# A hybrid encoder layer on eight cores: the 1025th query by stationary values, the last projection in pieces of 512, 320 and 192 tokens, another order of the preparation banks, cross-attention's fillers one place up

## The chip, the cores and the metric

The kernel runs as one program on the eight cores of one Trainium2 chip. The metric is device time in microseconds (us) of the slowest core, as the median of several executions. A profile shows one execution, on its slowest core. Engines are called PE (matrix), ACT (scalar), DVE (vector), POOL (gpsimd) and SP (sync, here an issuer of transfers).

## What is computed

One layer, on 4 sequences of 2048 tokens of width 2048. The part that matters here, cut from the reference:

```python
z = h @ w_in                                  # h = rms_norm(x)
q, q_pe, k_nope, k_pe, v = ...                # latent branch (MLA), 8 heads, 128 + 64 wide
y_a = softmax(q k^T + q_pe k_pe^T) v @ w_o_mla
a   = softmax(dq0 dk0^T) - lam * softmax(dq1 dk1^T)   # differential branch, 8 heads, 2 x 64 wide
y_b = rms_norm(a @ dv) * (1 - lam_init) @ w_o_diff
x  += (sigmoid(gate_a) * y_a + sigmoid(gate_b) * y_b) @ w_out
x  += cross_attention(rms_norm(x), rms_norm(mem))     # 4 heads, 256 memory tokens
u   = depthwise_conv(rms_norm(x) @ w_up)              # width 3 along the tokens
x  += (silu(gate(u)) * val(u)) @ w_down
out = rms_norm(x)
```

The width-3 convolution needs one token of the neighbouring half.

## The kernel before

Two cores share a sequence. Each owns 1024 query tokens and sees all 2048 keys. Since the convolution needs the neighbour's first token, each core carries 1025 query tokens up to the up-projection (`Q = 1025`); the last one is the neighbour's query. Tokens lie along the free axis, features along the 128 partitions.

Stages on PE, in order: projections of x (to 414 us), attention (414 to 954 us), gates and output projections (to 1304 us), `w_out` (to 1416 us), cross-attention (to 1486 us), and the feed-forward part in four quarters, each an up-projection of 11 blocks and a down-projection (`down_part`).

**Attention** goes through 576 units (`UNITS`), 72 for a head: 48 of the differential branch ("d"), in three query groups of 384, 384 and 257 (`QA`), 16 key blocks each, and 24 of the latent branch ("m"), in the same groups, 8 pairs of key blocks each. For a unit, PE computes scores (`s_unit`, L610, or L618 and L620) into one of two pairs of PSUM banks, ACT takes the exponential (`exp_unit`, L999) into `pT`, one of four buffers, and PE multiplies by the values (`pv_unit`, L637). There `pT` is the stationary operand, in chunks of up to 128 queries, and the value block, with a column of ones for the denominator, is the moving one (129 columns). A group has three chunks: 3x128, or 3x86 for the group of 257. PE's order is scores of unit u+2, side work of unit u, values of unit u.

The side work prepares the latent branch of the same head: `qp`, `qn`, `kn`, `vm` and `turn` (rotation), at the places in the table `PLACES`, one row for even and one for odd heads. It also holds the turning of finished outputs (`turned`, L596) back to features on partitions. It all shares banks 6 and 7. `fill_bank` alternates between the two, and skips one that is only partly filled; `claim` waits until DVE has read the bank's last content. DVE takes its steps in the same order as PE: so the copy of `kn` (L1361) stands behind the three rotation steps of `turn`, if `turn` stands ahead of the last part of `kn`. The steps "rest" and "fin" of the differential branch (difference, sum of squares, root on ACT) come 5 and 11 units after a group's last one, "turned" 14 after.

**Cross-attention** has 12 steps (3 groups of 342 tokens, 4 heads). In a step PE puts a filler between scores and values: in the first 8 the query projection of the next group (`q_part`, 16 matmuls), in the last 4 two pairs of output tiles (`xo_pair`). The remaining 16 pairs follow. DVE adds each pair to x (`xo_add`).

**The end.** In quarters 0 to 2 the down-projection takes 3 groups of 342, 342 and 341 tokens for each of the 16 output blocks, 11 matmuls each. In the last it takes groups of 384, 384 and 256 tokens (`QL`), one after the other. DVE adds each result to x, ACT squares it, PE sums 16 squares with a matrix of ones (`row_sums`, L798), ACT makes the reciprocal root (L971, L974), and DVE (11 blocks, L1558, with the gain) and POOL (5 blocks, L1694) multiply. SP stores in four pieces.

POOL issues the weight loads in order, each behind the matmuls that free its slot. L1153 is a helper for all of DVE's `tensor_tensor`.

## Time and profile before

| | us |
|---|---|
| median of 3 runs (2437.87 to 2739.06) | 2438.29 |
| the profiled execution, whole | 2437.27 |
| its span, slowest core | 2435.6 |
| PE busy | 2371.5 (97% of the span) |
| PE's share of the chain that ended last | 94% |
| DVE busy | 1223.4 |
| ACT busy | 991.5 |
| POOL busy | 141.8 |
| attention stage, from the first exponential to the last | 414.4 to 951.9 |
| granted PE clock, mean of the slowest core | 0.995 |

The span is from the first to the last instruction of a core; the whole execution has 1.7 us more. The eight cores' spans are 2431.8 to 2435.6 us. A busy PE is not PE at its peak: a matmul's duration includes its way through the array, so the distance between the starts of two matmuls is the number to count with.

### The profile page before, as it was taken

How to read it: one execution, taken by the hardware profiler on the slowest of the kernel's cores; microseconds unless marked ns; L12 is line 12 of the kernel's file. 1: busy time of each engine (PE TensorE's matmuls, PEld its weight loads, DVE VectorE, ACT ScalarE, POOL GpSimd, SP SyncE). 2: the span in 40 equal slices, each digit the busy share in tenths (PEclk: the TensorE clock that was granted, in tenths of full speed). 3: DMA queues.
4: the chain of work that ended last, by engine and by line, in shares of the span. 5: the costliest groups of instructions: out<-in, count | busy, mean ns of one | idle time of the engine just before them, and what ended most of it. 6: DMA issues, size and time to landing. Idle time of an engine off the chain costs nothing.

```text
span 2435.6 us, 45363 instructions; the slowest of 8 cores (2431.8 to 2435.6 us)
## 1 busy us (share of the span) xinstructions
PE 2371.5 (97%) x17989; PEld 1582.3 (65%) x18040; DVE 1223.4 (50%) x2137; ACT 991.5 (41%) x1453; POOL 141.8 (6%) x235
## 2 busy tenths in 40 slices
PE   6999998999999999999999999999999999999997
PEld 2444465777777777666666666666666666666665
DVE  5745574445444443353333335763466356536655
ACT  3525674787878875121112347220122022102233
POOL 1000020000000000000000000000000000000002
PEclk9999999999999999999999999999999999999999
DMA  9513212000001003465557531444444344454443
GB/s 241 139 33 57 48 36 46 10 8 10 8 14 28 4 6 54 87 113 90 115 109 160 101 53 27 79 78 79 70 77 85 67 77 74 84 94 77 73 80 139
DMA packets 39373, 172.17 MB, mean 71 GB/s; under 512 B 3840, under 2 KB 10880, under 8 KB 30976
## 3 DMA queue, kind: packets, MB, share of 16 engines
q0 software_dynamic: 30240, 138.49, 32.9%
q1 hardware_dynamic: 8928, 30.78, 3.8%
q8 instruction: 149, 2.44, 0.4%
q14 instruction: 56, 0.46, 0.1%
HBM read 293.05 MB, written 8.39 MB: 124 GB/s over the span
## 4 chain that ended last, share of the span: by engine, by line
PE 94%; DMA 2%; ACT 1%; DVE 1%; issue 1%; POOL 0%; DVEq 0%; ACTq 0%; POOLq 0%
PE ps L817 25%; PE ps L829 13%; PE ps L695 9%; PE ps L489 7%; PE ps L637 7%; PE ps L714 5%; PE ps L702 5%; PE ps L450 4%; PE ps L610 4%; PE ps L618 2%; PE ps L620 2%; PE ps L420 2%; DMA xst<-xkv 2%; PE ps L582 1%; PE ps L726 1%; PE ps L757 1%
## 5 line engine op out<-in xcount | busy, mean ns | idle before, releaser
L817 PE MATMUL ps<-h,wslg 128*128 128x342 bf16 (+1 forms) x4224 | 615.8, 308 | 0.0
L817 PEld LDWEIGHTS ps<-h,wslg 128*128 128x128 bf16 x4224 | 409.8, 97 | 205.0
L999 ACT ACTIVATE pT<-ps 128x768 bf16<-128x768 f32 (+1 forms) x576 | 419.7, 741 | 98.4 <-PE ps L610 42.1
L1121 ACT ACTIVATE cbuf<-ubuf,cst 128x1025 f32<-128x1025 f32 x88 | 109.3, 1242 | 550.5 <-DVE ubuf L1153 550.5
L829 PE MATMUL ps<-aT,wslg 128*128 128x342 bf16 (+3 forms) x1848 | 270.0, 308 | 0.0
L829 PEld LDWEIGHTS ps<-aT,wslg 128*128 128x128 bf16 x1848 | 179.1, 97 | 89.7
L695 PE MATMUL ps<-hA,wslg 128*128 128x342 bf16 (+1 forms) x1440 | 224.2, 308 | 0.0
L637 PE MATMUL ps<-dv,pT 128*128 128x129 bf16 (+1 forms) x2304 | 195.2, 220 | 1.6
L695 PEld LDWEIGHTS ps<-hA,wslg 128*128 128x128 bf16 x1440 | 139.6, 97 | 69.4
L610 PE MATMUL ps<-dqm,dk 128*128 128x384 bf16 (+1 forms) x768 | 175.4, 310 | 8.4 <-DVE cqn L1332 3.8
L637 PEld LDWEIGHTS ps<-dv,pT 128*128 128x128 bf16 (+1 forms) x2304 | 161.7, 105 | 31.8 <-issue 3.1
L1582 DVE SCALAR_TENSOR_TENSOR cbuf<-ubuf,cst,cbuf 128x1025 f32<-128x1025 f32 x88 | 113.3, 1287 | 128.0 <-ACT cbuf L1121 128.0
L1153 DVE TENSOR_TENSOR ubuf<-ps,n_rstd 128x342 f32<-128x342 f32 (+1 forms) x264 | 126.4, 508 | 100.5 <-PE ps L817 88.7
L1690 POOL DMA_DIRECT2D wslg<-wflat x154 | 81.6, 531 | 1364.2 <-PE ps L817 630.9
L1051 ACT ACTIVATE sg<-sg 128x342 f32<-128x342 f32 (+1 forms) x96 | 46.9, 488 | 263.9 <-DVE sg L1153 263.9
L863 ACT ACTIVATE ropet<-ps 32x512 f32<-32x512 f32 (+2 forms) x240 | 127.7, 532 | 52.3 <-PE ps L489 47.6
L1153 DVE TENSOR_TENSOR xb<-ps,xb 128x342 f32<-128x342 f32 (+4 forms) x132 | 72.1, 547 | 131.6 <-PE ps L829 95.8
L1153 DVE TENSOR_TENSOR xa<-ps,xa 128x342 f32<-128x342 f32 (+4 forms) x132 | 70.5, 545 | 125.3 <-PE ps L829 86.1
L489 PE MATMUL ps<-hA,wsl 128*128 128x512 bf16 (+2 forms) x667 | 119.5, 338 | 0.3
L702 PE MATMUL ps<-dqm,wslg 128*128 128x342 bf16 x720 | 119.4, 308 | 0.0
L1585 DVE SCALAR_TENSOR_TENSOR cbuf<-ubuf,cst,cbuf 128x1025 f32<-128x1025 f32 x88 | 113.2, 1287 | 9.5 <-DVE cbuf L1582 0.5
L620 PE MATMUL ps<-qp,kpe 128*128 128x384 bf16 (+1 forms) x384 | 114.9, 308 | 0.0
(240 smaller groups left out, 2746.1 us busy)
## 6 DMA issues: line engine op xcount, KB each, us to landing
wslg<-wflat POOLq DMA_DIRECT2D x103, 512.0 KB, 5.5
wslg<-wflat POOLq DMA_DIRECT2D x23, 1024.0 KB, 12.7
wslg<-wflat POOLq DMA_DIRECT2D x28, 704.0 KB, 7.2
wsl<-wflat POOLq DMA_DIRECT2D x11, 1024.0 KB, 10.3
xst<-xkv SPq DMA_DIRECT2D x10, 1024.0 KB, 6.6
xst<-xkv POOLq DMA_DIRECT2D x6, 1024.0 KB, 27.9
xa<-xq SPq DMA_DIRECT2D x2, 2050.0 KB, 17.7
xb<-xq SPq DMA_DIRECT2D x2, 2050.0 KB, 15.9
```

What stands on the lines that cost most here:

```text
L489: m = pe.matmul(ps[0:rows, b, 0:n], lhsT=wv[:, kc, w0:w0 + rows], rhs=src(kc, c0, n), start=kc == 0, stop=kc == KC - 1)
L610: m = pe.matmul(ps[:, b, 0:n], lhsT=dk[:, h, p * 128:(p + 1) * 128], rhs=dqm[:, h, a, c0:c0 + n], start=True, stop=True)
L620: m = pe.matmul(ps[:, b, 0:n], lhsT=kpe[:, kc * 128:(kc + 1) * 128], rhs=qp[h % 2][:, c0:c0 + n], start=False, stop=True)
L637: m = pe.matmul(ps[0:qn_, b, ci * 130:ci * 130 + 129], lhsT=pT[:, u % 4, a, q0:q0 + qn_], rhs=value, start=kc == 0 and ci == 0, stop=kc == ...
L695: m = pe.matmul(ps[:, b, 0:n], lhsT=wvg[:, kc, cs], rhs=hq[:, kc, c0:c0 + n], start=kc == 0, stop=kc == KC - 1)
L702: m = pe.matmul(ps[:, b, 0:n], lhsT=wvo[:, kc, cs], rhs=src[:, kc, c0:c0 + n], start=kc == 0, stop=kc == 7)
L714: m = pe.matmul(ps[:, b, 0:n], lhsT=wv[:, kc, j % 2 * 128:j % 2 * 128 + 128], rhs=mt[:, kc, c0:c0 + n], start=kc == 0, stop=kc == KC - 1)
L817: m = pe.matmul(ps[:, b, 0:n], lhsT=wv[:, kc, :], rhs=h3[:, kc, c0:c0 + n], start=kc == 0, stop=kc == KC - 1)
L829: m = pe.matmul(ps[:, b, 0:n], lhsT=wv[:, kc, j % 2 * 128:j % 2 * 128 + 128], rhs=aT[:, kc, c0:c0 + n], start=kc == 0, stop=kc == CPQ - 1)
L863: a = act.activation(out=t[p ^ 32:(p ^ 32) + 32, r % 2, 768:768 + n], in_=ps[p:p + 32, b, 0:n], func=AF.Copy)
L999: act.activation(out=pT[:, u % 4, :, 0:n], in_=ps[:, u % 2 * 2:u % 2 * 2 + 2, 0:n], func=AF.Exp, scale=float(64.0 ** -0.5 if kind == "d" e ...
L1153: v.tensor_tensor(out=out, in0=in0, in1=in1, op=op).then_inc(DVE.sem, DVE.up(*event))
```

## The change

1. The third query group of attention has two chunks of 128 queries. The 1025th query (column 256 of the group, `HALO`) is multiplied with the value block as the stationary operand and one column of `pT` as the moving one (two in the differential branch, one for each softmax). Its denominators come from a matmul of ones with a small tile `ph`, into which POOL copies the column (128x2) of each unit but the last; the exponential that reuses that `pT` buffer waits for the copy. DVE finishes it in separate small operations.
2. `fill_bank` takes, of banks 6 and 7, the one whose last filling ended longest ago. `PLACES` moves several parts up by a unit; the even heads' first `turn` goes behind the last part of `kn` 0. The "turned" step of a differential head's second group comes 18 units after it, not 14.
3. In cross-attention one `q_part` of the second group is ahead of the first step, in bank 3; each later filler is one step up, and five steps hold output pairs, so that 14 pairs follow.
4. Quarters 0 to 2 of the down-projection take 1024 tokens in 2 groups of 512; the last takes groups of 512, 320 and 192. Each square is summed in its own matmul, put behind the third call after its own. ACT applies the gain to all 16 blocks, DVE multiplies 2 or 4 blocks in one operation (with the root broadcast over the blocks), POOL none.

```diff
-QL = [(0, 384), (384, 384), (768, 256)]
+QD = [(0, 512), (512, 512)]
+QL = [(0, 512), (512, 320), (832, 192)]
...
-    return [(0, 128), (128, 128), (256, 128)] if g < 2 else [(0, 86), (86, 86), (171, 86)]
+    return [(0, 128), (128, 128), (256, 128)][:3 if g < 2 else 2]
...
-    [("qp", 0, (0, 0)), ("qn", 0, (0, 1)), ("kn", 0, (2, 3, 4, 6)), ("turn", 0, (5,)), ("kn", 1, (7, 8, 9, 10)),
+    [("qp", 0, (0, 0)), ("qn", 0, (0, 1)), ("kn", 0, (2, 3, 4, 5)), ("turn", 0, (6,)), ("kn", 1, (6, 7, 8, 9)),
...
-            side[u + 14].append(("turned", "d", h, g))
+            side[u + (18 if g == 1 else 14)].append(("turned", "d", h, g))
...
-                fill_turn[0] += 1
-                if 6 + fill_turn[0] % 2 in unfinished:
-                    fill_turn[0] += 1
-                return claim(6 + fill_turn[0] % 2)
+                return claim(next(b for b in released if b not in unfinished))
+
+            def release(b):
+
+                released.remove(b)
+                released.append(b)
...
+                    if g == 2 and kind == "m":
+                        m = pe.matmul(ps[:, b, 260:261], lhsT=vm[:, kc, 0:128], rhs=pT[:, u % 4, a, HALO:HALO + 1],
+                                      start=False, stop=kc == 15, skip_group_check=True)
+                    if g == 2 and kind == "d" and a == 0:
+                        m = pe.matmul(ps[:, b, 260:262], lhsT=dv[:, p, h, 0:128], rhs=pT[:, u % 4, :, HALO],
+                                      start=False, stop=kc == 15, skip_group_check=True)
...
                 if u > 3:
                     aw.wait_ge(MM.sem, MM.at("pv", u - 4))
+                    if UNITS[u - 4][2] == 2 and UNITS[u - 4][3] < last_part(UNITS[u - 4][0]):
+                        aw.wait_ge(POOL.sem, POOL.at("halo", u - 4))
...
+                    ow.wait_ge(POOL.sem, POOL.at(*copied[0]))
+                    copied[0] = ("halo", u)
+                    ow.wait_ge(ACT.sem, ACT.at("exp", u))
+                    pool.tensor_copy(out=ph[:, 0 if kind == "d" else 1, 2 * p:2 * p + 2],
+                                     in_=pT[:, u % 4, :, HALO]).then_inc(POOL.sem, POOL.up("halo", u))
...
+            bank_of["qx", 1, 0] = claim(3)
+            q_part(1, 0, range(KC))
...
-                    if g < 2:
-                        bank_of["qx", g + 1, h] = claim(4 + h)
-                        q_part(g + 1, h, range(KC))
+                    if i < 7:
+                        qg, qh = divmod(i + 5, 4)
+                        bank_of["qx", qg, qh] = claim(4 + i % 4)
+                        q_part(qg, qh, range(KC))
...
+                    if qd == 3:
+                        for call in calls[0 if at_call == 5 else at_call - 3:at_call - 2]:
+                            square_sum(*call)
...
-                    if qd == 3 and g and j > 4:
-                        final(g - 1, j - 5)
-            for j in range(11):
-                final(2, j)
+                    if qd == 3 and g and 6 <= j < 14:
+                        final(g - 1, 2 * j - 12, 2)
+            for j in range(0, KC, 4):
+                final(2, j, 4)
```

The order of PE's instructions in the third query group of the first head, differential branch, with few places of side work (L610 and L629 are the scores, L637 and L656 the values, L582 and L604 are `vm`, L662 is the new product). Before:

```order
L610 MATMUL ps<-dqm,dk 128x257 x2
L582 MATMUL ps<-wslm,ckvn 128x128 x4
L637 MATMUL ps<-dv,pT 86x129 x6
L610 MATMUL ps<-dqm,dk 128x257 x2
L564 MATMUL ps<-qpa,cmat 128x257
L637 MATMUL ps<-dv,pT 86x129 x6
```

After:

```order
L629 MATMUL ps<-dqm,dk 128x257 x2
L656 MATMUL ps<-dv,pT 128x129 x2
L662 MATMUL ps<-pT,dv 128x2
L656 MATMUL ps<-dv,pT 128x129 x2
L629 MATMUL ps<-dqm,dk 128x257 x2
L604 MATMUL ps<-wslm,ckvn 128x128 x4
```

Six products of 129 columns became four and one of two columns.

PE's order around the first `turn` of an even head (L564 and L586 are `turn`, L572 and L594 are `kn`). Before:

```order
L564 MATMUL ps<-qpa,cmat 128x384
L637 MATMUL ps<-dv,pT 128x129 x6
L610 MATMUL ps<-dqm,dk 128x384 x2
L572 MATMUL ps<-ckvn,wslm 128x512
L637 MATMUL ps<-dv,pT 128x129 x6
L610 MATMUL ps<-dqm,dk 128x384 x2
L572 MATMUL ps<-ckvn,wslm 128x512
```

After:

```order
L594 MATMUL ps<-ckvn,wslm 128x512
L656 MATMUL ps<-dv,pT 128x129 x6
L629 MATMUL ps<-dqm,dk 128x384 x2
L586 MATMUL ps<-qpa,cmat 128x384
L594 MATMUL ps<-ckvn,wslm 128x512
L656 MATMUL ps<-dv,pT 128x129 x6
```

`turn` stood a unit ahead of the last part of `kn` 0, and stands a unit behind it, directly ahead of the first part of `kn` 1.

DVE's order at the end of the program (the last group's remaining additions, then the last multiplications). Before:

```order
L1558 SCALAR_TENSOR_TENSOR xb<-xb,cst,n_rstd 128x384
L1153 TENSOR_TENSOR xb<-ps,xb 128x256
L1558 SCALAR_TENSOR_TENSOR xb<-xb,cst,n_rstd 128x384
L1558 SCALAR_TENSOR_TENSOR xa<-xa,cst,n_rstd 128x256 x8
L1558 SCALAR_TENSOR_TENSOR xb<-xb,cst,n_rstd 128x256 x3
```

After:

```order
L1231 TENSOR_TENSOR xb<-ps,xb 128x192
L1231 TENSOR_TENSOR xb<-xb,n_rstd 128x2x320
L1231 TENSOR_TENSOR xb<-ps,xb 128x192 x2
L1231 TENSOR_TENSOR xa<-xa,n_rstd 128x4x192 x2
L1231 TENSOR_TENSOR xb<-xb,n_rstd 128x4x192 x2
```

Behind the last addition there were eleven operations of 256 columns, and now four of 768.

## Rows read from the trace of the kernel before

**Rows 1.** Part 5 of the page: one line of matmuls, and its weight loads.

```profile
L817 PE MATMUL ps<-h,wslg 128*128 128x342 bf16 (+1 forms) x4224 | 615.8, 308 | 0.0
L817 PEld LDWEIGHTS ps<-h,wslg 128*128 128x128 bf16 x4224 | 409.8, 97 | 205.0
```

**Rows 2.** Groups by form: busy us, mean ns of one, idle before.

```profile
L999 ACT ACTIVATE pT<-ps 128x514 bf16<-128x514 f32 x192 | 113.0, 604 | 28.8 <-PE ps L610 13.4 <-PE ps L620 11.2 <-PE ps L564 0.5
...
L489 PE MATMUL ps<-hA,wsl 128*128 128x512 bf16 x283 | 63.5, 379 | 0.3
...
L1153 DVE TENSOR_TENSOR acc<-acc,x_sq 128x1024 f32<-128x1024 f32 x28 | 34.2, 1221 | 1.2
L1153 DVE TENSOR_TENSOR xb<-ps,xb 128x342 f32<-128x342 f32 x64 | 33.0, 515 | 72.3 <-PE ps L829 52.5 <-PE ps L714 19.8
...
L829 PE MATMUL ps<-aT,wslg 128*128 128x256 bf16 x88 | 9.8, 272 | 0.0
```

**Rows 3.** Windows: stretch, length, busy us (and count) of each engine.

```profile
684.70:701.10 16.40, 15.02 (x154) 10.70 (x154) 6.26 (x13) 13.14 (x17) 0.00 (x0) 1.00 0.01 2
716.80:731.00 14.20, 13.31 (x182) 11.98 (x179) 9.57 (x25) 10.07 (x21) 2.13 (x4) 1.00 0.41 60
...
784.00:795.90 11.90, 11.51 (x153) 10.36 (x154) 6.52 (x18) 9.59 (x19) 1.06 (x2) 1.00 0.23 35
812.20:818.50 6.30, 6.30 (x85) 5.91 (x83) 1.61 (x5) 4.83 (x9) 0.00 (x0) 1.00 0.01 3
```

**Rows 4.** Timeline of PE, units without side work: start, length.

```profile
789.54 0.38 PE L610 MATMUL ps<-dqm,dk 128*128 128x257 bf16 x2
...
790.77 0.38 PE L610 MATMUL ps<-dqm,dk 128*128 128x257 bf16 x2
```

**Rows 5.** Timeline of all engines around 828 us.

```profile
826.27 1.14 DVE L1153 TENSOR_TENSOR qp<-qpt 64x384 bf16<-64x384 f32 x2
...
827.44 0.69 DVE L1361 CAST kn<-ps 128x512 bf16<-128x512 f32 x1
...
828.28 0.38 PE L572 MATMUL ps<-ckvn,wslm 128*128 128x512 bf16 x1 [1.23 <-DVE kn L1361]
```

**Rows 6.** Waits of PE in the attention stage, longest first.

```profile
PE ps L572 <- DVE kn L1361: 6.5, 8, 1.2
...
PE ps L596 <- DVE od L1407: 2.3, 4, 0.6
```

**Rows 7.** Timeline of PE: the three short turning matmuls.

```profile
758.21 0.28 PE L596 MATMUL ps<-cmat,om 86*128 86x86 bf16 x3
```

**Rows 8.** Groups of POOL by form.

```profile
L1694 POOL TENSOR_TENSOR xb<-xb,n_rstd 128x256 f32<-128x256 f32 x5 | 3.9, 814 | 12.0 <-ACT n_rstd L974 12.0
...
L181 POOL MEMSET const-bfloat16-1.0<- 128x1 bf16 x1 | 0.1, 112 | 0.0
```

**Rows 9.** Timeline, start of cross-attention.

```profile
1427.88 0.45 PE L769 MATMUL ps<-qx,kx 128*128 128x342 bf16 x2 [2.46 <-DVE qx L1153]
```

**Rows 10.** Chain of waits in order of time, cross-attention's last part.

```profile
1469.20 17.18 PE ps L757 x112
```

**Rows 11.** Timeline of the end, last output group.

```profile
2420.90 0.42 DVE L1153 TENSOR_TENSOR xb<-ps,xb 128x256 f32<-128x256 f32 x1 [0.25 <-PE ps L829]
...
2423.72 0.95 DVE L1558 SCALAR_TENSOR_TENSOR xa<-xa,cst,n_rstd 128x256 f32<-128x256 f32 x1 [1.87 <-ACT n_rstd L974]
```

**Rows 12.** Transfers to the output: count, KB each, median us to landing.

```profile
outT<-xb SPq DMA_DIRECT2D x1, 640.0 KB, 4.4
...
outT<-xb SPq DMA_DIRECT2D x1, 384.0 KB, 3.0
```

**Rows 13.** Groups from 2423 us on: DVE's last multiplications.

```profile
L1558 DVE SCALAR_TENSOR_TENSOR xa<-xa,cst,n_rstd 128x256 f32<-128x256 f32 x8 | 5.4, 746 | 1.9 <-ACT n_rstd L974 1.9
...
L1558 DVE SCALAR_TENSOR_TENSOR xb<-xb,cst,n_rstd 128x256 f32<-128x256 f32 x3 | 1.3, 473 | 0.0
```

**Rows 14.** Timeline, SP's last issues.

```profile
2430.40 0.95 SPq L1734 DMA_DIRECT2D outT<-xb  x2
```

More of the change, by code:

```diff
@@ L653, in _ @@
                         turned(*what)
+                    elif step == "halo_sum":
+                        halo_sum()
                 pv_unit(u)
@@ L788, in _ @@
                     emptied[3] = (ACT, ("xinv_ln", g, h))
-            for g in range(1, 3):
-                for jp in range(8):
-                    xo_pair(g, jp)
+            for pair in range(10, 24):
+                xo_pair(*divmod(pair, 8))
             def row_sums(nm, g, b, sq, n, squared):
@@ L800, in row_sums, with square_sum @@
                 emptied[b] = (ACT, (nm, "ln", g))
+            def square_sum(j, g):
+                n = QL[g][1]
+                if j == 0:
+                    bank_of["n8", g] = claim(6 + g % 2)
+                pw.wait_ge(ACT.sem, ACT.at("n8", "sq", g, j))
+                m = pe.matmul(ps[:, bank_of["n8", g], 0:n], lhsT=ones[:, :], rhs=sq8[g % 2][:, j, 0:n], start=j == 0,
+                              stop=j == KC - 1)
+                if j == KC - 1:
+                    m.then_inc(MM.sem, MM.up("n8", "sum", g))
+                    emptied[bank_of["n8", g]] = (ACT, ("n8", "ln", g))
             for qd in range(NQ):
@@ new lines, in o_diff @@
+                after("d_part", h, g, nc_ - 1)
+                for ci in range(nc_):
+                    v.scalar_tensor_tensor(out=do[:, 0, ci, 0:128], in0=do[:, 0, ci, 0:128], scalar=dinv[:, 0, ci:ci + 1],
+                                           in1=do[:, 1, ci, 0:128], op0=ALU.mult,
+                                           op1=ALU.add).then_inc(DVE.sem, DVE.up("d_diff", h, g, ci))
+                if g == 2:
+                    after("halo_part", h)
+                    v.scalar_tensor_tensor(out=dh[:, h:h + 1], in0=do[:, 0, 2, 0:1], scalar=hden[:, 0:1], in1=hden[:, 1:2],
+                                           op0=ALU.mult, op1=ALU.add).then_inc(DVE.sem, DVE.up("halo_diff", h))
@@ L1446, in _ @@
                         fin(*what)
-                    else:
+                    elif step == "halo_sq":
+                        after("halo_diff", 7)
+                        tt(hsq[:, :], dh[:, :], dh[:, :], ALU.mult, "halo_sq")
+                    elif step == "halo_fin":
+                        halo_fin()
+                    elif step == "turned":
                         turned(*what)
@@ L1690, in _ @@
                 pool.dma_start(out=tile[:, s, 0:nk * n], in_=src).then_inc(w.sem, w.up(*name))
-            for g, (c0, n) in enumerate(QL):
-                ow.wait_ge(ACT.sem, ACT.at("n8", "rstd", g))
-                for j in range(11, KC):
-                    pool.tensor_tensor(out=xr(j, c0, n), in0=xr(j, c0, n), in1=n8_rstd[:, c0:c0 + n],
-                                       op=ALU.mult).then_inc(POOL.sem, POOL.up("final", g, j))
         @block.sync
```

235 lines of the change are left out of this document (154 added, 81 removed), and 10 rows, old and new, of the table PLACES.

## The prediction

> **What bounds the kernel now.** I read the shares first. PE is busy for 97% of the span and holds 94% of the chain that ended last, so what counts is PE's own work plus the places where it waits. Then the distance between matmuls. 4224 matmuls of the up-projection take 615.8 us, 145.8 ns each, while one is shown as 308 [rows 1]: of a shown duration some 162 ns is the way through the array. From 342 to 512 columns the duration grows from 308 to 379 ns [rows 1, 2], 0.417 ns a column. So a matmul costs 0.417 ns a column plus 3.3 ns: 57 ns for 129 columns, 110 for 257, 217 for 512, and 137 and 83 for the new 320 and 192; the row of 256 columns, 272 ns less 162, fits [rows 2].
>
> Next the windows of attention [rows 3]. Group 0 of an even head takes 16.4 us with PE busy 15.0; group 2 takes 14.2 in an even and 11.9 in an odd head; the latent branch's group 2 is all PE, 6.30 of 6.30. And the loop: in units of group 2 without side work, scores start at 789.54 and, two units later, at 790.77 [rows 4]: 1.23 us for two, 0.615 each, while their PE work is 2 x 110 + 6 x 57 = 560 ns. The ring is scores 0.38 [rows 4], exponential 0.604 [rows 2], and the remaining 0.25 for the two signals, PE to ACT and back; it serves every second unit because there are two pairs of score banks. So in these units neither PE nor ACT is the bound, the round trip is.
>
> **The change, part by part.** The sum is made against the profiled execution, 2437.3 us, which is 1.0 below the median.
>
> *Third query group.* A differential unit loses 2 x 57 ns and gains a two-column matmul, a latent one loses 2 x 57 and gains two one-column ones. No row shows so short a matmul. From below it is nothing (an added instruction can't give time back), from above it is the 57 ns of the one it replaces; three matmuls of 86 columns stand in 0.28 us [rows 7], less 0.22 for one that is 0.03 to 0.04 each, so I take 35 ns. PE work then is 480 ns in a differential and 4 x 110 + 4 x 57 + 70 = 740 ns in a latent unit. The exponential also gets a wait for POOL. What that costs when the copy is long done lies between nothing and one of the two signals, 0.12; I take 0.05. The ring becomes 1.28 us for two differential units, and for latent ones, whose scores take 0.22 more, 1.50.
>
> Differential group 2, by pairs of units, each the greater of ring and PE work. Side work in the even head after the change: the first pair has 16 `vm` matmuls and all of `qp`, 2.3 us; the second `qn`, 1.4; one has `vm` and `turn`, 1.3; five are ring, 6.4. That is 11.4, and by the same count before 12.1, with 14.2 measured: 2.1 us are stalls. The wait of the turning for `od` [rows 6], 2.3 us in four, goes, as the turning moves to a place 4 units later; I take 0.7 a head, and leave the other 1.4, the root steps on ACT above all. After: 12.8, 1.4 less. Odd head: 11.0 by count before, 11.9 measured; after, 2.1 + 1.25 + 6 x 1.28 = 11.0 again: **nothing**, since the ring has taken all that PE gives back. Latent group 2: 8 x 0.75 = 6.0 instead of 6.3. The turning that moves adds 0.17 to the latent group 0, and DVE's shorter copy of `do` (260 columns for 390) takes about as much off.
>
> *Banks and places.* PE waited 6.5 us for the copy of `kn`, 8 times [rows 6]: four of 1.2, in even heads, the others in odd ones. The rows around 828 us show the even case: DVE does the rotation's sums for 1.14 us, then the copy for 0.69, and PE stands 1.23 [rows 5]. Now `kn` 0 is filled before `turn`, so its copy goes first. PE comes back to the bank after values, scores and `turn`, about 1.05 us; copy and signals take 1.25. So 0.2 stays and about 1.2 goes: the new order still takes this bank a unit after it was filled, and it is the place of `turn` that helps. In odd heads the bank taken is the turning's, read earlier; 0.3 goes. The rest of the moves within group 1 is none.
>
> Attention: even heads 1.2 + 1.4 + 0.3 = 2.9, odd ones 0.3 + 0 + 0.3 = 0.6, four of each: **14.0 us less**.
>
> *Cross-attention.* PE waits 2.46 us before the first step, for the norm's root and what follows it [rows 9]. The moved `q_part` is 16 x 146 ns = 2.33 and lies inside that wait. The twelve steps keep their length, because the one step that loses a projection gains two pairs, 16 matmuls too. Behind them stand 14 pairs instead of 16; these go at DVE's pace, 112 matmuls in 17.18 us [rows 10], 1.23 a pair. So 2.4 less; nothing, if ACT's squares for the next norm end the stage instead; 2.6 at most. POOL and SP issue nothing there that is moved past.
>
> *Down-projection, quarters 0 to 2.* 528 times, 1025 columns and 3 fixed parts become 1024 and 2: 3.7 ns, 2.0 us in all. The last quarter has as many columns and matmuls as before. The weight loads lie under the matmuls as now.
>
> The Trainium skill ("TensorE: Matmul & The Clock Gate", section "LDWEIGHTS (loading the stationary operand)") gives a load P/1.2 ns, 107 ns for 128 columns. By that the 83 ns matmuls would wait for their loads, 24 ns x 176 = 4.2 us more, and so would the one-column products. The trace has values matmuls every 57 ns with a 128-column load each, so by it loads don't set the distance down to 57 ns; below that no row speaks.
>
> *The end.* All squares now are summed between the calls: PE does 16 x (217 + 137) + 13 x 83 ns = 6.7 us of it before its last call, before 16 x 2 x 163 ns = 5.2; so 1.5 later. From the last addition's start (2420.90) to the first last multiplication (2423.72) [rows 11] it is 2.8 us with 16 sums between; with one sum behind a 192-column addition and square I count 2.2, so 0.6 less. Eleven multiplications take 5.4 + 1.3 = 6.7 us; those beside POOL's take 746 ns in the mean, the last three, alone, 473 [rows 13]. Four of 768 columns, alone: from 515 ns at 342 and 1221 at 1024 columns [rows 2] 0.96 each, 3.8: 2.9 less. From SP's last pair of issues to the span's end are 5.2 us (2430.40 [rows 14] to 2435.6), with 640 KB last; now one issue of 393 KB, which lands in 3.0 and not 4.4 [rows 12]: 1.6 less. Together 3.6 less. The middle groups: DVE has 0.28 + 0.74 us a call against PE's 0.99, so it falls back by little. ACT has a square and a gain, about 0.9. If either were slower by 0.1 a call, 1.5 us would come back.
>
> Sum: 14.0 + 2.4 + 2.0 + 3.6 = 22.0. The profiled execution would be 2415.3, the median **2416 us**.
>
> **The rivals.**
> - *The ring takes it all.* Attention's stalls are replaced by others: DVE has more small operations in the queue ahead of copies, ACT one more wait, and `kn` 1 still asks for the bank filled last. For it: odd heads' group 2 is at the ring already [rows 3, 4]. Against: the waits that go have names and sizes [rows 6]. Attention then gives 2 to 7 us: 2423 to 2429.
> - *More of the stalls go.* PE's removed work in attention is 128 x (114 - 35) + 64 x (114 - 70) ns = 12.9 us, and the waits of rows 6 are 8.8. If both went in full, 21.7: 2408; with the ring in the way I can't see more than 2405.
> - *POOL sets the pace* (the other side). Each copy waits for the one before and for its exponential. POOL's rows are 0.11 us for one element and 0.81 for 256 columns with two inputs [rows 8]; a copy of two elements is near the first. At 0.3 to 0.4 with its waits it hides under 0.64 a unit. From about 0.65 it decides. 22 copies a head stand against about 12 + 6 us of units, so at c us each the price is 8 x (22c - 18): at 1.1 us a copy 50 us on top of the forecast, 2466. The point where the whole is slower than before is about 0.95.
> - *Loads set the distance of the narrow matmuls.* A load is shown as 97 ns [rows 1], and only its overlap hides it. If the 192-column matmuls came every 97 and not 83 ns, the last quarter would be 176 x 14 ns = 2.5 us longer; short ones at 57 take 8 x 16 x 22 ns = 2.8 us back in latent units: 2421. Against: values matmuls of 129 columns come every 57 ns with a full load each. The Trainium skill's figure above is this rival in a sharper form.
>
> **Chances.** Forecast (2411 to 2421): 0.55. The ring: 0.22. More stalls go: 0.14. Loads: 0.05. POOL: 0.04. The range that leaves out 2 in 10 is 2407 to 2429. Faster by over 2% (below 2389.5) would need twice all that I see; 2% is also about what a measurement of this kernel can tell from no change. Slower by over 2% (above 2487) needs POOL at 1.2 us or more.
>
> **What would show it.** Windows of the changed kernel: group 2 of an odd head at 11.9, of an even one at 12.8, latent group 2 at 6.0, group 0 of an even head at 15.2. PE's waits: `kn` from 6.5 to 1 or 2 us, `od` gone. POOL's copies under 0.4 us, with no wait of ACT for POOL. In cross-attention the wait of 2.46 under 0.3. From the last call's last matmul to the span's end about 10 us, now 14.8. It would be wrong if scores and exponentials turned a ring shorter than 1.23 us, which would free the odd heads too, or if POOL appeared among ACT's waits.

## The result, and the profile after

| | before | changed |
|---|---|---|
| median, us | 2438.0 (3 executions, 2437.87 to 2438.29) | 2416.76 (4 executions, 2415.97 to 2417.84) |
| ratio | | 0.9913, 95% interval 0.9902 to 0.9925 |
| profiled execution: time, span | 2437.3, 2435.6 | 2416.83, 2414.7 |

The prediction was 2416 with a range of 2407 to 2429. Forecast were 22.0 us less than the 2438.29 known then; measured are 21.2 less, 0.9%, and the interval of the ratio lies below 1. Executions that took over 1.5% longer, in which some cores were granted a lower clock for long stretches, are left out here and below.

The sum was made stage by stage, so it is read stage by stage. I took the stages from the first and last start of a kind of instruction, on all eight cores of each profile, and give the median of the cores (last quarter: of the cores named):

| stage | before | changed | difference | forecast |
|---|---|---|---|---|
| attention (first to last exponential) | 536.3 | 521.5 | -14.8 | -14.0 |
| from there to the first up-projection | 537.7 | 534.8 | -2.9 | -2.4 |
| from there to the last quarter's down-projection | 850.0 | 847.8 | -2.2 | -2.0 |
| last quarter's down-projection, cores 4 to 7 | 81.7 | 84.0 | +2.3 | +1.5 |
| the same, cores 0 to 3 | 81.7 | 86.5 | +4.8 | +1.5 |
| behind the start of its last matmul | 15.1 | 10.3 | -4.7 | -5.1 |

Ahead of attention stands a stage that the change leaves alone: 413.3 us before, 412.3 after, with 411.7 to 414.5 on single cores. That is why spans differ by a little more or less than the table's sum.

First the windows that answer to [rows 3]: group 0 of an even head, group 2 of an even and of an odd head, group 2 of the latent branch, on core 1, the slowest of this profile (start and end, length, busy us and count of PE, its loads, DVE, ACT, POOL; then granted clock, DMA share, GB/s).

```profile
675.40:690.70 15.30, 15.10 (x156) 10.64 (x153) 6.23 (x15) 13.06 (x17) 0.00 (x0) 1.00 0.01 2
706.20:718.90 12.70, 11.98 (x166) 10.57 (x163) 8.88 (x24) 9.84 (x20) 3.44 (x16) 1.00 0.01 1
770.80:783.10 12.30, 10.93 (x140) 9.09 (x138) 5.87 (x18) 9.32 (x19) 3.64 (x16) 1.00 0.01 3
799.30:805.30 6.00, 6.00 (x85) 5.49 (x82) 1.61 (x5) 4.81 (x8) 1.30 (x7) 1.00 0.01 3
```

Group 0 lost 1.1 us, the even head's group 2 1.5 and the latent one 0.3. The odd head's group 2 lost nothing: PE's busy time there fell from 11.51 to 10.93 us, and the length went from 11.9 to 12.3. That is the ring of the prediction, the round trip of scores and exponential that sets the pace of units without side work. In PE's timeline of the same head (start, length), answering to [rows 4], units without side work now repeat every 1.28 us for two, where it was 1.23:

```profile
777.28 0.38 PE L629 MATMUL ps<-dqm,dk 128*128 128x257 bf16 x2 [0.40 <-ACT pT L1061]
...
778.56 0.38 PE L629 MATMUL ps<-dqm,dk 128*128 128x257 bf16 x2 [0.16 <-ACT pT L1061]
778.78 0.28 PE L656 MATMUL ps<-dv,pT 128*128 128x129 bf16 x2
778.89 0.17 PE L662 MATMUL ps<-pT,dv 128*128 128x2 bf16 x1
778.92 0.27 PE L656 MATMUL ps<-dv,pT 128*128 128x129 bf16 x2
```

The last three rows price the two-column matmul: it starts at 778.89 and the next one at 778.92, so it takes some 30 ns with its full weight load; I had taken 35, worked out from [rows 7]. (The shown 0.17 us is the way through the array.)

PE's waits in attention, answering to [rows 6] (total us, times, longest):

```profile
PE ps L629 <- ACT pT L1061: 5.7, 20, 0.4
PE ps L629 <- DVE cqn L1410: 3.8, 1, 3.8
PE ps L637 <- ACT pT L1061: 2.1, 9, 0.4
PE ps L616 <- DVE dqm L1524: 1.2, 1, 1.2
```

The 6.5 us for `kn` and the 2.3 for `od` are gone altogether. POOL's copies are short, as I had said; but ACT's list has an entry that I had said would not be there. In order, POOL's group, ACT's wait, one of the copies, and the exponential four units later, which names POOL:

```profile
L1764 POOL COPY ph<-pT 128x2 bf16<-128x2 bf16 x176 | 34.3, 195 | 478.4 <-ACT pT L1061 258.7 <-PE ps L629 219.3 <-POOL ph L1764 0.4
```

```profile
ACT pT L1061 <- POOL ph L1764: 3.2, 8, 0.5
```

```profile
774.42 0.18 POOL L1764 COPY ph<-pT 128x2 bf16<-128x2 bf16 x1 [1.46 <-ACT pT L1061]
```

```profile
776.53 0.60 ACT L1061 ACTIVATE pT<-ps 128x514 bf16<-128x514 f32 x1 [0.43 <-POOL ph L1764]
```

The copy had ended at 774.60, 1.9 us before the exponential began, and the copies behind the other seven had ended 1.9 to 2.4 us before too. So ACT did not stand idle for POOL: the list names one of several signals, and another one ended these waits.

At the end, answering to [rows 11, 13, 14]: four multiplications of 768 columns at 0.95 us each, as estimated (0.96). From the first of them to the span's end it is 7.7 us, where it was 11.9: 4.2 less, and the forecast had 4.5.

```profile
2406.97 1.83 DVE L1231 TENSOR_TENSOR xa<-xa,n_rstd 128x768 f32<-128x768 f32 x2 [1.92 <-ACT n_rstd L1034]
...
2408.72 1.82 DVE L1231 TENSOR_TENSOR xb<-xb,n_rstd 128x768 f32<-128x768 f32 x2
2409.74 1.27 SPq L1864 DMA_DIRECT2D outT<-xb  x2
```

What did not fit is the last quarter on PE. Windows of core 1, and the last two of core 4, in the same profile (the seventh figure, ahead of the last two, is the granted clock):

```profile
2373.00:2382.00 9.00, 9.00 (x68) 6.41 (x66) 8.94 (x12) 5.58 (x12) 0.00 (x0) 1.00 0.62 233
2382.00:2390.00 8.00, 8.00 (x63) 6.25 (x61) 4.13 (x7) 4.84 (x11) 0.00 (x0) 0.81 0.70 265
2390.00:2400.00 10.00, 10.00 (x109) 9.95 (x107) 5.87 (x13) 7.69 (x20) 0.00 (x0) 0.87 0.13 47
```

```profile
2382.00:2390.00 8.00, 8.00 (x91) 7.49 (x90) 2.92 (x8) 6.14 (x15) 0.00 (x0) 1.00 0.38 144
2390.00:2400.00 10.00, 9.80 (x117) 9.46 (x115) 8.72 (x18) 7.90 (x21) 0.00 (x0) 1.00 0.61 210
```

Cores 0 to 3 were granted 0.81, between the two levels of 1.2 and 2.4 GHz, from 2381 or 2382 us on for 15 us; cores 4 to 7 kept 1.00. It costs 2.5 us (86.5 against 84.0). The other 0.8 over the forecast may be a wait in the first calls. PE's waits from 2300 us to the end, core 5:

```profile
PE ps L853 <- ACT sq8a L1212: 1.4, 2, 0.7
```

One of the two is at 2333 us, where PE comes to sum three squares of the first calls; the other belongs to the last sum.

So the questions for the experiments: is the clock's stretch due to the new last quarter; are the three parts of attention worth what each was given; is the cross part; and what makes the ring 1.28.

### The profile page after: what moved, and what is told of

Read it like the earlier page. It is cut to its first block, busy times and chain, and to the rows that moved or that the text cites. A ratio compares the mean times of both kernels' runs of the same rounds, so it can differ in the third digit from the quotient of the medians.

```text
span 2414.7 us, 44815 instructions; the slowest of 8 cores (2409.5 to 2414.7 us)
## 1 busy us (share of the span) xinstructions
PE 2361.5 (98%) x17401; PEld 1515.6 (63%) x17401; DVE 1207.9 (50%) x2103; ACT 1008.6 (42%) x1488; POOL 161.9 (7%) x396
## 4 chain that ended last, share of the span: by engine, by line
PE 95%; ACT 1%; DMA 1%; DVE 1%; issue 1%; POOL 0%; DVEq 0%; ACTq 0%; POOLq 0%
PE ps L874 25%; PE ps L886 13%; PE ps L738 9%; PE ps L509 7%; PE ps L656 7%; PE ps L757 5%; PE ps L745 5%; PE ps L470 5%; PE ps L629 4%; PE ps L637 2%; PE ps L639 2%; PE ps L440 2%; PE ps L594 1%; PE ps L769 1%; PE ps L802 1%; PE ps L530 1%
## 5 line engine op out<-in xcount | busy, mean ns | idle before, releaser
L886 PE MATMUL ps<-aT,wslg 128*128 128x512 bf16 (+2 forms) x1320 | 271.1, 365 | 0.0
L886 PEld LDWEIGHTS ps<-aT,wslg 128*128 128x128 bf16 x1320 | 127.6, 97 | 139.3
L629 PE MATMUL ps<-dqm,dk 128*128 128x384 bf16 (+1 forms) x768 | 175.1, 310 | 12.6 <-ACT pT L1061 5.7
L656 PE MATMUL ps<-dv,pT 128*128 128x129 bf16 x2048 | 182.8, 220 | 0.0
L656 PEld LDWEIGHTS ps<-dv,pT 128*128 128x128 bf16 x2048 | 145.0, 98 | 31.4 <-issue 0.7
L1231 DVE TENSOR_TENSOR xb<-ps,xb 128x512 f32<-128x512 f32 (+6 forms) x108 | 68.2, 632 | 134.7 <-PE ps L886 98.4
L1231 DVE TENSOR_TENSOR xa<-ps,xa 128x512 f32<-128x512 f32 (+6 forms) x108 | 66.6, 630 | 129.6 <-PE ps L886 91.0
L637 PE MATMUL ps<-qn,kn 128*128 128x384 bf16 (+1 forms) x384 | 114.6, 308 | 2.3 <-ACT pT L1061 2.1
## 6 DMA issues: line engine op xcount, KB each, us to landing
wsl<-wflat POOLq DMA_DIRECT2D x11, 1024.0 KB, 10.3
```

What stands on the lines that cost most here:

```text
L629: m = pe.matmul(ps[:, b, 0:n], lhsT=dk[:, h, p * 128:(p + 1) * 128], rhs=dqm[:, h, a, c0:c0 + n], start=True, stop=True)
L637: pe.matmul(ps[:, b, 0:n], lhsT=kn[:, kc * 128:(kc + 1) * 128], rhs=qn[:, c0:c0 + n], start=True, stop=False)
L656: m = pe.matmul(ps[:, b, ci * 130:ci * 130 + 129], lhsT=pT[:, u % 4, a, q0:q0 + qn_], rhs=value, start=kc == 0 and ci == 0, stop=kc == 15, ...
L886: m = pe.matmul(ps[:, b, 0:n], lhsT=wv[:, kc, j % 2 * 128:j % 2 * 128 + 128], rhs=aT[:, kc, c0:c0 + n], start=kc == 0, stop=kc == CPQ - 1)
L1231: v.tensor_tensor(out=out, in0=in0, in1=in1, op=op).then_inc(DVE.sem, DVE.up(*event))
```

## The experiments

Each is the changed kernel with one edit. Stage lengths are medians over the eight cores of its profile, as in the table. Times are compared with 2416.7 us, the median of the changed kernel's seven executions (2415.1 to 2417.8).

### The last quarter's pieces

```diff
-QL = [(0, 512), (512, 320), (832, 192)]
+QL = [(0, 384), (384, 384), (768, 256)]
```

> The changed kernel with one line other: the last quarter of the down-projection goes by 384, 384 and 256 tokens as before, with the new sums, gains and multiplications kept. In the profile of the changed kernel the granted clock of the cores 0 to 3 falls to 0.81 for 15.1 us from 2381 us on, inside the 320-column group and 9 us after the first stores of the first group began; cores 4 to 7 stay at 1.00. Theory A, the narrow groups bring the clock down (many starts and weight loads a microsecond): no stretch at 0.81 on any core, the last quarter on PE 3 us shorter, the work behind its last matmul 1.8 us longer (multiplications of 1024 instead of 768 columns, four times 0.26 us; the last store 524 instead of 393 KB, 0.7 us), together 2415.6 us. Theory B, the clock falls because the first stores and DVE's wide multiplications of a finished group run beside a full PE: the stretch is there again, some 15 us long, but starts earlier, after the first group of 384 tokens (about 2365 us), and the time is 2418.6 us. Theory C, the clock of die 0 fell in that one execution by chance: no stretch here, and the median of the changed kernel would itself be too low to hold such a loss.

Measured: 2418.3 us (median of 2417.4, 2418.3 and 2418.8). The time alone is that of theory B. The profile is of a longer execution of this kernel, in which every core is granted 0.81 for 1960 to 2150 us, by pairs of neighbouring cores. It begins at 733 or 770 us on four of the cores, and ends at 2141 or 2181 us on the other four. Through the last quarter, cores 0, 1, 6 and 7 had 0.81, and cores 2 to 5 had 1.00. Windows of core 0 and of core 2 in that quarter:

```profile
2635.00:2735.00 100.00, 99.68 (x567) 61.26 (x565) 42.03 (x67) 52.78 (x98) 1.59 (x3) 0.81 0.28 78
```

```profile
2657.00:2741.00 84.00, 83.20 (x572) 55.19 (x570) 42.05 (x67) 52.59 (x99) 1.58 (x3) 1.00 0.33 93
```

So the same level comes without the narrow groups, and begins and ends far from the first stores of the last quarter. On cores 2 to 5 the quarter takes 84.2 us, and 12.1 to 12.5 behind the start of its last matmul, 2 us more than in the changed kernel. That is where the extra 1.6 us of the time can come from, without any stretch.

The second had `QL = [(0, 512), (512, 256), (768, 256)]`.

> The changed kernel with its last quarter by 512, 256 and 256 tokens: the first group's stores and multiplications stand where they stand in the changed kernel, the matmuls behind them have 256 columns (110 ns at full clock) instead of 320 and 192. Theory A (narrow groups): the 192-column matmuls are gone, but 256 is narrower than 320, so the stretch at 0.81 begins at the same time or is there only in part; Theory B (stores and wide multiplications beside a full PE): the stretch begins again at 2381 to 2382 us on cores 0 to 3, and the time is that of the changed kernel plus the 1.8 us that the wider last group costs behind the last matmul, 2418.6 us. If no clock falls: 2415.6 us.

Measured: 2416.9 us (median of 2416.8, 2416.9, 2417.9), and a profile with 1.00 on all cores through the quarter. It took 83.9 us, and 12.3 behind the start of its last matmul: 2.0 more than in the changed kernel, where I had said 1.8. So in the stage the narrow last group is worth its 2 us. In whole times, 2416.9 against 2416.7, they don't show: the slowest core counts, and single executions differ by as much.

Then the changed kernel itself again:

> The changed kernel itself once more. Its first profile has a stretch of 15.1 us at a granted clock of 0.81 on cores 0 to 3 inside the last quarter of the down-projection, and that quarter took 86.5 us there against 84.0 on cores 4 to 7; two kernels with the same last quarter (other parts undone) showed no such stretch and 84.0 us on every core. If the stretch is chance, the quarter is 84.0 us on all cores here, and the core that has it pays 2.5 us; the median stays within 2414.5 to 2417. If the last quarter of this kernel brings it on, it is there again from 2381 us on.

Measured: 2416.2 us (median of 2415.1, 2416.2, 2417.1), and no stretch: 84.0 us on every core. Eight profiles of kernels with this very last quarter (this one and seven of those below), 64 cores, show none. A window of core 1 of this run, where core 1 of the first profile had 63 matmuls in the same 8 us:

```profile
2382.00:2390.00 8.00, 8.00 (x82) 6.98 (x81) 3.98 (x8) 5.62 (x14) 0.00 (x0) 1.00 0.61 228
```

So theory C holds for the stretch: it belonged to that execution. What set it off is open. The Trainium skill ("TensorE: Matmul & The Clock Gate", section "Seeing it yourself") has a clock of 13/16, which is 0.81, that a whole die takes once three of its cores run dense matmuls, and that holds while the load lasts. The level agrees. The rest doesn't: in the changed kernel's first profile all eight cores ran matmuls for 900 us at 1.00 before it, and it ended after 15 us under the same load; in the profile of the first experiment two cores of a die had 0.81 while the other two had 1.00.

The wait of 0.8 us was tried by itself:

```diff
-                        for call in calls[0 if at_call == 5 else at_call - 3:at_call - 2]:
+                        for call in {5: calls[0:1], 6: calls[1:3], 7: calls[3:5]}.get(at_call, calls[at_call - 3:at_call - 2]):
```

> The changed kernel with the sums of the first five calls of the last quarter spread: one after the sixth call, two after each of the next two, where the changed kernel has three at once. There PE waits 0.67 us for ScalarE, which has a square and a gain to do for each call (0.61 and 0.73 us) and five calls end nearly together. If that wait is the part of the last quarter's length that the prediction missed, the quarter goes from 84.0 to 83.2 us and the time falls by 0.7; if it only moves behind the next call, nothing changes. A comparison of whole times can hardly tell 0.7 us, the quarter's length in the profile can.

Measured: the quarter is 83.15 us, 0.84 less, and that on every core. Of PE's two waits one is left (again core 5, the same stretch):

```profile
PE ps L853 <- ACT sq8a L1212: 0.7, 1, 0.7
```

So this was the 0.8 over the forecast. The time is 2414.6 us (2413.0, 2414.6, 2415.6), lower by 2.1, of which the quarter explains 0.8; the rest is inside the spread.

### Attention by parts

The banks undone, the table `PLACES` as before, and the turning put back:

```diff
-            side[u + (18 if g == 1 else 14)].append(("turned", "d", h, g))
+            side[u + 14].append(("turned", "d", h, g))
...
-                return claim(next(b for b in released if b not in unfinished))
+                fill_turn[0] += 1
+                if 6 + fill_turn[0] % 2 in unfinished:
+                    fill_turn[0] += 1
+                return claim(6 + fill_turn[0] % 2)
```

> The changed kernel with its second part undone: the preparation banks taken in turn as before, the table of places as before, and the turning of group 1 back at 14 units behind. The third query group, the cross fillers and the end stay changed. By the steps of the prediction the copy of kn comes back with 1.2 us in even heads and 0.3 in odd ones, and the wait for od with 0.7 in even heads: 4 x (1.2 + 0.3 + 0.7) = 8.8 us, 2425.6 us. Rival: the two traces show 0.7 us less in group 1 of odd heads, which the prediction had at nothing; if that is this part's work too, 4 x 0.7 more, 2428.4 us. Second rival: the waits only move, as the ring of scores and exponentials holds the unit anyway: under 4 us, below 2421 us. The wait of PE for kn, none in the changed kernel, should be 6 us again.

Measured: 2424.2 us (2423.2 to 2426.4). Attention takes 530.7 us, 9.2 more than with the part, and PE's waits for `kn` and `od` are back:

```profile
PE ps L598 <- DVE kn L1443: 6.5, 8, 1.2
...
PE ps L620 <- DVE od L1502: 2.6, 4, 0.7
```

So the size was right (8.8 forecast). The whole time rose by 7.5 only, though the median core's span rose by more than the 9.2. Attention takes 529.2 to 530.8 us here, and 520.6 to 522.8 in the changed kernel, where the slowest core counts. On six of the eight cores here 1.8 us come on top at the start of the gates, behind attention, where half the clock is granted for a time (536.65 us to the first up-projection, against 534.8). The third query group is what remains against the kernel before: 536.3 less 530.7 is 5.6 us, where the prediction's terms make 5.2.

Then the turning alone, put back to 14 units:

> The changed kernel with the turning of group 1 back at 14 units behind instead of 18; the bank rule and the table of places stay changed. The prediction gives the moved turning 0.7 us in each even head, as the wait for od goes: 2.8 us, 2419.5. Undoing the whole second part (rule, table and turning) lengthened attention by 9.3 us. Rival: since the turning now falls among the vm fills of group 2, its bank comes later too and more than the wait of 2.3 us in four comes back: 4 us or more, 2421.

Measured: 2413.9 us (2413.4, 2413.9, 2415.9), attention 521.6 us, where the changed kernel's two profiles have 521.5 and 522.0. It costs **nothing**. The wait is there:

```profile
PE ps L616 <- DVE od L1498: 1.5, 4, 0.4
```

By group (sum over the eight heads on core 0, from first exponential to first exponential): group 2 of the differential branch is 101.6 instead of 100.4 us, 0.3 in each even head, and group 0 of the latent branch, into which the turning had moved, 63.9 instead of 65.3. What the move takes from one it gives to the other. All of the 9.2 us is the bank rule with its table; no run separates the rule from the table.

### Cross-attention

My first attempt undid the fillers on PE and DVE only:

> The changed kernel with its cross-attention fillers as before: no query projection of the next group inside the wait for the norm's root, and 16 pairs of the output projection left behind the last step instead of 14. The prediction has this part at 2.4 us: 2419.2 us, and PE's wait before the first step is 2.4 us again. Rival: the up-projection's start hangs on ACT's squares of the next norm, so that the stage ends when it did: 2416.8 us.

Measured: 2422.0 us (2422.0, 2422.0, 2422.3), 5.3 more. But the change also moves ScalarE's steps for the next norm one place up, and I had left those. PE's waits from 1396 to 1480 us show what that did, core 0:

```profile
PE ps L812 <- DVE qx L1229: 2.5, 1, 2.5
PE ps L826 <- DVE oc L1229: 1.7, 3, 0.6
PE ps L800 <- DVE xa L1229: 1.5, 1, 1.5
```

Only the first row is the wait in question. In the other two DVE was late because ScalarE stood waiting for additions that now came after it. The whole part undone:

```diff
-                    if i > 7:
-                        h3_chunks(0, 2 * i - 16)
-                        h3_chunks(0, 2 * i - 15)
+                    if g == 2 and h:
+                        h3_chunks(0, 2 * h - 2)
+                        h3_chunks(0, 2 * h - 1)
...
-            bank_of["qx", 1, 0] = claim(3)
-            q_part(1, 0, range(KC))
```

> The changed kernel with all of its cross-attention part undone: PE's fillers, VectorE's steps and also ScalarE's early norm steps of the first group, which the run before this (fillers undone alone) had left one place early. That run cost 5.4 us, not the 2.4 that the prediction gives the part, and its steps and pairs were longer than in either kernel. If ScalarE's early norm steps waited there for additions that came later, this run is at 2416.8 + 2.4 to 2.9 us, about 2419.5, and first exponential of attention's end to the first up-projection matmul is back at 537.6 us. If the cross part itself is worth 5 us or more: 2422.

Measured: 2418.8 us (2418.6 to 2419.7), 2.1 more. From the last exponential to the first up-projection it is 537.4 us on two cores, 2.6 more than the 534.8 with the part; the forecast was 2.4. On five others it is 1.7 us more still, and on one, which lost clock at the start of the gates too, 3.1. This is the start of cross-attention on one of the five, the wait and the windows before and behind it, core 0:

```profile
1411.15 0.45 PE L812 MATMUL ps<-qx,kx 128*128 128x342 bf16 x2 [2.46 <-DVE qx L1231]
```

```profile
1406.00:1410.00 4.00, 2.69 (x19) 1.55 (x17) 0.00 (x0) 2.00 (x3) 0.00 (x0) 1.00 0.96 164
1411.00:1414.00 3.00, 2.85 (x12) 1.59 (x13) 1.27 (x3) 1.88 (x4) 0.00 (x0) 0.58 1.04 169
```

Behind the wait the clock is granted 0.58 in the mean, so for most of it 1.2 GHz. In no profile of a kernel without the wait does a core show that here. A wait of 2.5 us was thus worth 2.6 on some cores and over 4 on others.

### The ring and POOL

POOL's copies left out, with ScalarE's wait for them:

```diff
-                    if UNITS[u - 4][2] == 2 and UNITS[u - 4][3] < last_part(UNITS[u - 4][0]):
-                        aw.wait_ge(POOL.sem, POOL.at("halo", u - 4))
...
-                    halo_copies("d", name[1] - 1)
```

> The changed kernel without GpSimd's 176 two-element copies and without ScalarE's waits for them; the last token's denominators are then summed over ones instead of the copied exponentials, which is left out of the computation, while PE does the same matmuls. The prediction put the wait of the exponential for the copy at 0.05 us a ring, 1.28 us for two units instead of 1.23. If it is right: the pitch of two pure units of group 2 goes back to 1.23, 8 heads x 6 rings x 0.05 = 2.4 us less, 2414.4. Rival: the copy is done long before and costs nothing, the ring's 0.05 comes from elsewhere, or the ring never was what set the units' pace: below 0.5 us of change, 2416.5 us.

Measured: 2412.7 us (median of 2411.0, 2412.6, 2412.8, 2413.3), attention 518.6 us, 2.9 less. Two units take 1.23 us again:

```profile
776.03 0.38 PE L629 MATMUL ps<-dqm,dk 128*128 128x257 bf16 x2
...
777.26 0.38 PE L629 MATMUL ps<-dqm,dk 128*128 128x257 bf16 x2
...
778.49 0.38 PE L629 MATMUL ps<-dqm,dk 128*128 128x257 bf16 x2
```

That could still be the copies or the wait. So the wait was kept and only put first:

```diff
+                if u > 3 and UNITS[u - 4][2] == 2 and UNITS[u - 4][3] < last_part(UNITS[u - 4][0]):
+                    aw.wait_ge(POOL.sem, POOL.at("halo", u - 4))
                 aw.wait_ge(MM.sem, MM.at("scores", u))
                 if u > 3:
                     aw.wait_ge(MM.sem, MM.at("pv", u - 4))
-                    if UNITS[u - 4][2] == 2 and UNITS[u - 4][3] < last_part(UNITS[u - 4][0]):
-                        aw.wait_ge(POOL.sem, POOL.at("halo", u - 4))
```

> The changed kernel with one order turned round: ScalarE's wait for the copy of four units before stands ahead of its wait for the scores, not behind it. Nothing is left out. Without the copies and this wait the kernel took 4 us less and two pure differential units of group 2 took 1.23 us instead of 1.28. Theory A: the 0.05 us is what one more wait costs when it stands between the scores' signal and the exponential, though it is long fulfilled; ahead of the scores' wait it is served while ScalarE is idle. Then two units take 1.23 us, the latent units of group 2 go from 6.05 to 5.94, and the time is that of the kernel without copies, 2412.7. Theory B: the copies themselves hold something (they read the buffer, they share a port with VectorE), so that the order makes no difference: 1.28 and 2416.5 us.

Measured: 2411.1 and 2411.4 us, attention 518.7 us, and the copies are all there:

```profile
775.86 0.38 PE L629 MATMUL ps<-dqm,dk 128*128 128x257 bf16 x2 [0.38 <-ACT pT L1061]
...
777.09 0.38 PE L629 MATMUL ps<-dqm,dk 128*128 128x257 bf16 x2
...
778.31 0.38 PE L629 MATMUL ps<-dqm,dk 128*128 128x257 bf16 x2
```

```profile
L1764 POOL COPY ph<-pT 128x2 bf16<-128x2 bf16 x176 | 35.4, 201 | 474.7 <-ACT pT L1061 255.4 <-PE ps L629 218.8 <-POOL ph L1764 0.4
```

Theory A. The copies cost nothing (attention is 518.6 us without them and 518.7 with them); the wait for a copy, long fulfilled, costs 0.05 us in a ring if it stands behind the wait for the scores, and nothing if it stands ahead of it. The whole time fell by 5.5 us, more than the 2.8 of attention. The other stages are unchanged in the median core, and the rest lies in which core is the slowest: none loses clock at the start of the gates here.

The rival that POOL sets the pace was brought about, each copy made four times, each behind the one before:

> The changed kernel with each of GpSimd's 176 copies done four times in a row, each behind the one before; one takes 0.19 us in the profile, so that a unit costs GpSimd some 0.9 us. This is the prediction's rival that GpSimd sets the pace, brought about: it put the point from which it decides at 0.65 us a unit and the price at 8 x (22c - 18) us, for c = 0.9 14 us, 2431. If the waits hide it (four buffers of exponentials, copies that catch up outside group 2): under 3 us, 2419. If the whole chain of a copy comes on top of each unit's pace, more: 22 x 8 x (0.9 - 0.64) = 46 us.

Measured: 2521.4 and 2521.9 us, 105 more than the changed kernel; attention 621.2 us. POOL's timeline in group 2, and ACT's:

```profile
846.55 0.82 POOL L1765 COPY ph<-pT 128x2 bf16<-128x2 bf16 x3 [0.19 <-POOL ph L1768]
847.50 0.19 POOL L1768 COPY ph<-pT 128x2 bf16<-128x2 bf16 x1
847.88 0.82 POOL L1765 COPY ph<-pT 128x2 bf16<-128x2 bf16 x3 [0.19 <-POOL ph L1768]
```

```profile
846.45 0.60 ACT L1061 ACTIVATE pT<-ps 128x514 bf16<-128x514 f32 x1 [0.62 <-POOL ph L1768]
847.78 0.60 ACT L1061 ACTIVATE pT<-ps 128x514 bf16<-128x514 f32 x1 [0.72 <-POOL ph L1768]
```

A unit costs POOL 1.33 us, not 0.9: each copy waits about 0.14 us for the one before to be signalled. At c = 1.33 the prediction's price, 8 x (22c - 18), is 90 us, and attention lost 99.7. On core 0, which lost 103, group 2 itself has 58 of it (differential 100.4 to 149.3 us, latent 48.8 to 57.5) and the group 0 behind each has the other 46. There two things meet: the last copies are still to be waited for (the one on core 4 ends at 860.0, 2.9 us into the latent group 0), and PE, after its waits, is at the lower clock. The window of an odd head's group 2 on core 4 has 14.10 us of PE work in 18.70 at a granted 0.80 in the mean, where the changed kernel had 10.93 at 1.00; the latent group 0 behind it has 0.74 and takes 11.5 us, where it was 8.2. What each of the two takes is not separated.

```profile
838.50:857.20 18.70, 14.10 (x140) 10.42 (x138) 5.86 (x18) 9.95 (x20) 10.27 (x52) 0.80 0.01 2
```

```profile
857.20:868.70 11.50, 10.23 (x82) 6.86 (x81) 4.10 (x15) 6.45 (x8) 2.56 (x10) 0.74 0.25 37
```

### The two edits that helped, together

> The changed kernel with the two edits together that each gave something: ScalarE's wait for the copy ahead of the wait for the scores (attention 2.7 us shorter in the mean of six cores, whole times about 5 less), and the first sums of the last quarter spread (that quarter 0.84 us shorter). They lie in different stages, so they should add: attention 518.8 us, last quarter 83.15, time 2410 to 2411 us. If the quarter's 0.84 comes back as a wait somewhere behind, 2411.2, the time of the first edit alone.

Measured: 2410.3, 2410.5, 2410.9, 2411.4 and 2436.0 us, a median of 2410.9. The last of them had cores 0 and 1 late by some 26 us, at a granted 0.985 in the mean, and the other six at 2406 to 2409. Beside them the kernel before had 2436.2 to 2439.1 and one of 2462.9; the ratio is 0.9898, with an interval from 0.983 to 0.9966. In the profile attention is 519.4 us and the quarter 83.15. Four of the five lie below every execution of the changed kernel. Over the wait's edit alone it is 0.4 us ahead in time, less than the 0.84 of the quarter, and so few executions don't tell those apart.

## Why the prediction was right, and where it was not

*What bounds the kernel.* Right. PE's fixed price a matmul held: down-projections fell by 2.2 us (2.0 forecast), and the 192-column matmuls come every 83 ns at full clock. Eleven of them span 1.07 us, less 0.24 for one, over ten:

```profile
2403.51 1.07 PE L886 MATMUL ps<-aT,wdc 128*128 128x192 bf16 x11
```

So the rival of the weight loads is refuted down to that, and, by the 30 ns of the two-column matmul, to well below the 97 ns that a load is shown as. The Trainium skill's P/1.2 ns for a load ("TensorE: Matmul & The Clock Gate", section "LDWEIGHTS (loading the stationary operand)") sets no distance here.

*Third query group.* 5.2 forecast, 5.6 measured, and for partly wrong reasons. I had put most of it into the even head's group 2. With this part alone that group went from 14.11 to 13.87 us only. The larger gains stand in the latent group 0 (66.6 to 63.9 us over eight heads on core 0), in group 1 of odd heads (0.3 each) and in the latent group 2 (50.4 to 48.8, 1.6 where 2.4 was forecast). The odd head's group 2 gave nothing, as forecast; it is 0.1 longer. That the sum fits is in part luck.

*Banks and places.* 6.0 forecast for the banks and 2.8 for the turning; 9.2 and nothing measured. **The step that failed is the turning's wait for `od`, "I take 0.7 a head".** The wait went, and gave 0.3 in an even head; and the turning's matmuls lengthened the group they moved to by as much (1.4 us over eight heads, 0.17 each). I had written that 0.17 and then taken it off against a shorter copy, which belongs to another part. The bank rule and its table gave 3.2 more than I had: besides 1.1 in group 0 of even heads they gave 0.35 in group 1 of odd heads, where I had written "none", and 0.65 in group 2 of even ones. The 1.2 us for group 0 of even heads came close, but not by its own working: of a wait of 1.23 us with 0.2 staying, 1.0 goes and not 1.2, and in the trace nothing of the wait stays. The errors of 3.2 and 2.8 are as large as the terms, and that they cancel to 0.4 us is luck.

*The ring.* The 0.05 us was right in size, and the run with the wait put first shows what it is: the wait itself, and not the copy. I had written that ACT would show no wait for POOL, and that the prediction would be wrong if it did. It shows 3.2 us in 8, but the copies had ended 1.9 us or more before; the sign was badly chosen, as the list can name a signal that had come long ago.

*Cross-attention.* 2.4 forecast, 2.6 measured, and a loss of clock of 1.7 us on some cores avoided, which I didn't have. The kernel before's own profile was read on core 4, which had none; its cores 1 and 6 had it, 539.2 us against 537.7.

*The end.* **The term of 3.6 us was mis-sized.** On cores 4 to 7 it gave 2.4: PE's part was +2.3 and not +1.5, because ACT has 1.34 us of work for each of the first calls and five of them end together, and I had checked ACT for the middle groups only. The part behind the last matmul was -4.7 against -5.1. In the profiled execution, on cores 0 to 3, the 0.81 took the other 2.5, and the end gave nothing there.

Together: 14.8 + 2.9 + 2.2 + 2.4 = 22.3 us in the stages without the stretch, 21.2 in the medians of the times. The forecast of 22.0 rests on errors of 3.2 and 2.8 us in opposite directions in one stage. The rival that POOL decides is far from this kernel's 0.19 us a copy. Its price was near (90 against 99.7 us at the real cost), but it had no lower clock in it, and its formula begins to cost at 0.82 us a unit, where the text beside it says 0.65.

## What to carry to other kernels

- Where an instruction has several waits, put first the one that is fulfilled early and last the one that is late. What stands behind the late one is paid for every time, 0.05 us here, and in a round trip that sets the pace this was 2.8 us of attention.
- A list of waits can name an engine that was done long ago. Look at when the named instruction ended before you believe it.
- A wait that goes is no gain by itself: ask what the moved step costs where it now stands. Undo each part on the chip before believing a sum that fits.
- When undoing a part for an experiment, undo it on every engine. Fillers back in place with ScalarE's steps left early cost 5.3 us, and the whole part undone 2.1.

## What the runs showed of the hardware

- A wait that was fulfilled long ago took 0.05 us of ScalarE, if it stood behind the wait that was late (1.28 against 1.23 us for two units).
- A granted clock of 0.81 on one die for 15 us, once in thirteen profiles, with 1.00 on the other die: 2.5 us. In the fourteenth, of the first experiment, the same level went by pairs of neighbouring cores, for some 2000 us on each.
- After a wait of PE of 1.2 to 2.5 us some cores were granted 1.2 GHz for a time and others, with the same program, were not: 1.5 to 1.7 us each time. One case is the start of the gates, core 0 of the changed kernel's second profile (the wait, and the windows before and behind it). Core 1 has the same wait of 1.20 and no loss.

```profile
938.49 0.27 PE L616 MATMUL ps<-cmat,om 128*128 128x128 bf16 x2 [1.20 <-DVE dqm L1524]
```

```profile
936.00:939.00 3.00, 1.50 (x23) 1.14 (x20) 1.18 (x7) 0.60 (x1) 1.25 (x3) 0.98 0.00 0
939.00:943.00 4.00, 4.00 (x18) 2.17 (x16) 0.30 (x2) 0.00 (x0) 0.00 (x0) 0.59 0.60 101
```

- POOL's copy of two elements is 0.19 us, and one that waits for the one before adds 0.14 us for the signal, so that four in a row cost 1.33.
